# Token tiles requested between modulation slabs, and a new order of single units in a two-layer trunk

**Trace summary.** How to read it: one execution, slowest core, us unless ns; L and a number is a source line. 1 busy time by engine, 2 the same in 40 slices (tenths; PEclk the granted TensorE clock), 3 DMA queues, 4 the chain that set the end, 5 groups by cost and what they waited for, 6 DMA issues and landing times.

```text
span 1151.5 us, 11913 instructions
## 1 busy us (share of the span) xinstructions
PE 1105.1 (96%) x4259; PEld 593.2 (52%) x4259; DVE 593.3 (52%) x1235; ACT 362.1 (31%) x838; POOL 176.5 (15%) x168
## 2 busy tenths in 40 slices
PE   5999999899999999999999999999999999999988
PEld 1765555455554444555544444444455555556654
DVE  0456566576746376666410216511346654446776
ACT  1522112244422345444300112112234434334440
POOL 0301000098632200000000003300011210000000
PEclk9899999999999999999999999999999999999999
DMA  9914240457653101001003040222021030200001
GB/s 351 332 3 147 77 147 1 146 194 246 214 197 129 55 1 56 1 1 55 1 0 128 0 159 1 73 73 73 1 73 46 28 109 1 74 1 1 1 1 73
DMA packets 47345, 94.16 MB, mean 82 GB/s; under 512 B 2886, under 2 KB 4711, under 8 KB 47287
## 3 DMA queue, kind: packets, MB, share of 16 engines
q1 hardware_dynamic: 43701, 84.56, 21.0%
q10 hardware_dynamic: 3330, 8.67, 2.0%
q0 software_dynamic: 256, 0.18, 0.4%
HBM read 91.17 MB, written 2.23 MB: 81 GB/s over the span
## 4 chain that ended last, share of the span: by engine, by line
PE 90%; DVE 4%; SPq 2%; DMA 1%; ACT 1%; issue 1%; POOL 0%; DVEq 0%; ACTq 0%; POOLq 0%
PE ps L741 48%; PE ps L1004 10%; PE ps L932 7%; PE ps L1040 4%; PE ps L1062 4%; PE ps L904 3%; PE ps L951 2%; PE ps L916 2%; PE ps L983 2%; PE ps L1052 2%; PE ps L973 2%; PE ps L758 2%; DVE pool_mem L1199 1%; DMA xs_all<-in_x_dram 1%; PE ps L783 1%
## 5 line engine op out<-in xcount | busy, mean ns | idle before, releaser
L741 PE MATMUL ps<-ring,hT 128*128 128x512 f32 x736 | 320.5, 593 | 1.0 <-DVE hT L1183 1.0
L741 PEld LDWEIGHTS ps<-ring,hT 128*128 128x128 f32 x736 | 138.0, 190 | 165.4 <-issue 164.2
L741 PE MATMUL ps<-hT,ring 128*128 128x512 f32 (+1 forms) x512 | 172.2, 495 | 7.9 <-DVE pool_mem L1199 7.9
L741 PEld LDWEIGHTS ps<-hT,ring 128*128 128x128 f32 x512 | 98.6, 195 | 75.1 <-issue 67.6
L1821 POOL TENSOR_SCALAR stat<-stat 128x8 f32<-128x8 f32 (+3 forms) x52 | 20.4, 392 | 752.9 <-DVE stat L1379 237.5
L932 PE MATMUL ps<-ring,hT 128*128 128x512 f32 x192 | 88.9, 594 | 0.8 <-DVE pool_mem L1434 0.8
L1411 DVE TENSOR_REDUCE stat<-ps 128x1 f32<-128x768 f32 x64 | 60.9, 952 | 52.4 <-PE ps L1040 52.2
L1004 PE MATMUL ps<-ring,hT 128*128 128x512 f32 x192 | 85.7, 593 | 1.6 <-DMA ring<-in_ev_w_out_dram 1.6
L1478 DVE TENSOR_TENSOR pool_mem<-ps,pool_mem 128x512 f32<-128x512 f32 x36 | 24.8, 688 | 92.1 <-PE ps L1004 87.0
L1822 POOL TENSOR_TENSOR stat<-stat 128x8 f32<-128x8 f32 (+3 forms) x52 | 66.1, 1271 | 4.3
L1199 DVE SCALAR_TENSOR_TENSOR pool_mem<-ps,halftap,pool_mem 128x254 f32<-128x254 f32 (+3 forms) x96 | 59.1, 616 | 3.4
(11 more groups left out here) (202 smaller groups left out, 1439.2 us busy)
## 6 DMA issues: line engine op xcount, KB each, us to landing
ring<-in_mod_w_dram SPq DMA_DIRECT2D x10, 2048.0 KB, 8.0
ring<-in_od_w_in_dram SPq DMA_DIRECT2D x8, 2048.0 KB, 8.0
ring<-in_ev_w_in_dram SPq DMA_DIRECT2D x7, 2048.0 KB, 9.0
pool_mem<-la_rows_dram SPq DMA_DIRECT2D x24, 512.0 KB, 6.6
ring<-in_ev_w_out_dram SPq DMA_DIRECT2D x4, 1536.0 KB, 6.5
ring<-in_od_w_out_dram SPq DMA_DIRECT2D x2, 2048.0 KB, 8.0
ring<-in_mod_w_dram ACTq DMA_DIRECT2D x1, 2048.0 KB, 9.1
pool_mem<-in_mod_w_dram SPq DMA_DIRECT2D x1, 2048.0 KB, 20.4
```

The source lines that it names most:

```text
L741: mm = pe.matmul(bank[:, 0:width], lhs_of(k), rhs_of(k), start=(k == 0), stop=(k == count - 1))
```

**Old kernel.**

| what | value |
|---|---|
| median time of 3 runs | 1152.93 us (1152.9 to 1155.31) |
| profiled execution, its own time | 1153.43 us |
| its span | 1151.5 us |
| PE busy | 1105.1 us, 96% |
| DVE / ACT / POOL busy | 593.3 / 362.1 / 176.5 us |
| chain that ended last, share of PE | 90% |
| 0 to 33 us: PE busy, DMA share, rate | 16.03 us, 0.99, 359 GB/s |
| 33 to 60 us: PE busy, granted clock, DMA share | 27.00 us, 0.91, 0.93 |
| 86 to 290 us: PE busy, DVE busy | 195.90 of 204 us, 131.41 us |
| 560 to 720 us: PE busy, DVE busy | 157.47 of 160 us, 44.23 us |
| 1130 to 1152 us: PE busy | 16.82 of 22 us |
| one 128x1024 tile: square (ACT), inverse root (POOL), normalisation (DVE) | 1.06, 0.19 + 0.55, 0.75 us |

**Task.**

```
for li in range(2):
    shift, scale, gate = split(silu(c) @ mod_w[li] + mod_b[li], 3)     # the same for c_ctx
    hx = rms_norm(x, norm_w[li]) * (1 + scale) + shift                  # the same for ctx -> hc
    if li == 0:   # window attention beside a two-way state-space scan
        q, k, v, ga, z, xbc, dt = split(h @ ev_w_in)
        xbc = silu(depthwise_conv(xbc, conv_w, conv_b))                 # 5 taps
        y   = rms_norm(bidir_ssd(xbc, softplus(dt)) * silu(z), ssm_norm)
        out = concat([attention(q, k, v) * silu(ga), y]) @ ev_w_out
    else:         # differential attention
        q, k, v, g = split(h @ od_w_in)
        out = (rms_norm(diff_attend(q, k, v)) * silu(g)) @ od_w_out
    x = x + gate * out                                                  # ctx too after layer 0
```

**Change tried.** The first two token tiles are requested after the second modulation slab, ahead of the third and fourth. The transposes of a tile (`trp` on TensorE) become a stage apart from the eviction into `hT` (`trt`), and tiles 0 and 1 are transposed before the third modulation product; the transposed values wait in banks 2 to 5. The modulation rows of layer 0 are no longer summed to rows, copied and transposed; four small products per slab (`modpick`) write the summed columns straight into bank 6. In the convolution the small single units (`dt`, `mod`, `modsum`, `diag`) stand between a block's two products. Banks are given out by the first piece of a unit, and a unit in pieces holds its bank until its last piece. The y stages are spread over three pieces, ahead of the piece's product. One output slab is requested when half of the products of the unit that reads its place's former content for the last time are done. In layer 1 one product moves from the last head's turn to the place after its transposes.

```
+HALF_READ = ("opart", 0, T_ORDER[-1], O_PARTS // 2 - 1)
 def stages_layer0():
-    st += [("mod", 0, 0), ("mod", 0, 1), ("modsum", 0, 0), ("mod", 0, 2), ("modsum", 0, 1), ("mod", 0, 3)]
-    st += [("modsum", 0, 2), ("modsum", 0, 3), ("modcol", 0), ("norm", 0, 0), ("norm", 0, 1), ("trt", 0)]
+    st += [("mod", 0, 0), ("mod", 0, 1), ("modpick", 0), ("norm", 0, 0), ("norm", 0, 1), ("trp", 0), ("trp", 1)]
+    st += [("mod", 0, 2), ("modpick", 1), ("mod", 0, 3), ("modpick", 2), ("modpick", 3), ("modcol", 0), ("trt", 0)]
     for t in range(2, NT + 2):
         st += [("norm", 0, t)] if t < NT else []
-        st += [("trt", t - 1)] if t <= NT else []
+        st += [("trt", t - 1)] if t == 2 else [("trp", t - 1), ("trt", t - 1)] if t <= NT else []
         st += [("kvdt", t - 2)]
...
-        st += [("xbc", f, 1), ("xbc", f, 0)]
-        if n >= 1 and conv_order[n - 1] not in (10, 11):
-            st.append(("xtr", conv_order[n - 1]))
+        st.append(("xbc", f, 1))
...
         if n - 1 in early:
             st.append(("modsum",) + early[n - 1])
+        if 5 <= n < 5 + NT:
+            st.append(("diag", n - 5))
+        st.append(("xbc", f, 0))
+        if n >= 1 and conv_order[n - 1] not in (10, 11):
+            st.append(("xtr", conv_order[n - 1]))
...
-        if 5 <= n < 5 + NT:
-            st.append(("diag", n - 5))
...
         if late:                                    # pieces of z
-            parts[1].append(late.pop(0))
-            parts[3] += late
-            late = []
+            for j in range(1, 4):
+                parts[j].insert(0, late.pop(0))
...
             if late:                                # pieces of out0
-                parts[1].append(late.pop(0))
-                parts[-1] += late
-                late = []
+                for j in (1, 3, 5):
+                    parts[j].insert(0, late.pop(0))
...
-        now = [fill.pop(0) for _ in range(1 + (n in (1, 2, 3, 9, 31)))]
+        now = [fill.pop(0) for _ in range(1 + (n in (1, 2, 3, 9)))]

+def unit_banks():
+    bank, turn = [None] * len(UNITS), [None] * len(UNITS)
+    last, turns, held = [-2, -1, -3], [0, 0, 0], set()
+    for n, s in enumerate(STAGES):
+        u = {"zpart": ("z",), "opart": ("out0",)}.get(s[0], (s[0],)) + (s[1:3] if s[0] in ("zpart", "opart") else s[1:])
+        if u not in UNIT:
+            continue
+        m = UNIT[u]
+        if bank[m] is None:
+            bank[m] = min((b for b in range(3 if m in THREE_BANKS else 2) if b not in held), key=lambda b: last[b])
...
+            held.add(bank[m])
+        if s == u:
+            held.remove(bank[m])
+    return bank, turn

 # SyncE
-            for part in range(1, 4):
+            load_slab(SLAB_NO[("mod", 0, 1)])
+            for t in range(2):
+                load_tile(t)
+            for part in (2, 3):
                 load_slab(SLAB_NO[("mod", 0, part)])
             load_slab(SLAB_NO[("kvdt",)])
-            for t in range(NT):
...
+            for t in range(2, NT):
+                load_tile(t)
...
+                if stage == HALF_READ:
+                    sp.wait_ge(half_read, 1)
+                    load_slab(HALF_SLAB)

 # TensorE
+                elif kind == "modpick":
+                    wait_done(pe, ("mod", 0) + a)
+                    for j in range(4):
+                        col = 2 * (4 * a[0] + j)
+                        mm = pe.matmul(ps[:, 6, col:col + 2], mod_part0[:, a[0] % 2, j * P:(j + 1) * P], pick,
+                                       start=(col == 0), stop=True, skip_group_check=True)
+                    mm.then_inc(pick_ready, 1)
...
-                elif kind == "trt":
+                elif kind == "trp":
                     t = a[0]
                     pe.wait_ge(xhat_ready, t + 1)
```

More of the change, by code:

```diff
@@ L286 @@
                "k1", "v1", "q1", "g1", "hq", "hk", "pv1", "otr", "out1a", "out1b", "out1")
-UNITS = [s for s in STAGES if s[0] in UNIT_STAGES]
+UNITS = [s for s in STAGES if s[0] in UNIT_STAGES and s != ("modcol", 0)]
 UNIT = {s: n for n, s in enumerate(UNITS)}
@@ L290 @@
 THREE_BANKS = range(UNIT[("kvdt", 0)], max(UNIT[s] for s in UNITS if s[0] == "diag") + 1)
[L291 to L298, removed]
+def unit_banks():
[8 more added lines that the diff above has]
+            bank[m] = min((b for b in range(3 if m in THREE_BANKS else 2) if b not in held), key=lambda b: last[b])
+            turn[m] = turns[bank[m]]
+            turns[bank[m]] += 1
+            last[bank[m]] = n
+            held.add(bank[m])
+        if s == u:
+            held.remove(bank[m])
+    return bank, turn
+UNIT_BANK, UNIT_TURN = unit_banks()
 def slabs_of(stage):
@@ L343 @@
     LANDED.append(_landed[_p])
+HALF_SLAB = SLAB_NO[("out0", 1, 1)]
+assert PLACE[HALF_SLAB] == PLACE[SLAB_NO[("out0", 0, 0)]]
 def ordinal(kinds):
@@ L481, in build @@
         mod_blk = carve(S0 + 4608, P)[0:32, :]
-        mod_rows0 = carve(S0, 2 * D)[0:2, :]
         edges_f32 = carve(2 * P, 2 * P)
@@ L547, in build @@
         tri_in, edge_in, row2_in, xt_ready = sem("tri_in"), sem("edge_in"), sem("row2_in"), sem("xt_ready")
+        half_read = sem("half_read")
+        pick_ready, modc_done = sem("pick_ready"), sem("modc_done")
         xt_done = [sem(f"xt_done{n}") for n in range(2)]
@@ L601, in wait_done @@
             eng.wait_ge(unit_done[UNIT_BANK[n]], UNIT_TURN[n] + 1)
[L603 to L606, removed]
         def bank_of(stage):
@@ L682, in load_slab, with load_tile @@
                     sp.dma_start(dst, slab_source(key)).then_inc(arrived, 16)
-            for part in range(1, 4):
+            def load_tile(t):
+                src = x_in[t * P:(t + 1) * P, :] if t < NX else ctx_in[(t - NX) * P:(t - NX + 1) * P, :]
+                sp.dma_start(xin[:, t, :], src).then_inc(x_in_s[t], 16)
+            load_slab(SLAB_NO[("mod", 0, 1)])
+            for t in range(2):
+                load_tile(t)
+            for part in (2, 3):
                 load_slab(SLAB_NO[("mod", 0, part)])
             load_slab(SLAB_NO[("kvdt",)])
-            for t in range(NT):
-                src = x_in[t * P:(t + 1) * P, :] if t < NX else ctx_in[(t - NX) * P:(t - NX + 1) * P, :]
-                sp.dma_start(xin[:, t, :], src).then_inc(x_in_s[t], 16)
+            for t in range(2, NT):
+                load_tile(t)
             sp.dma_start(rows2[0:ROW_CONVB, :], ins["ev_conv_w"][0].rearrange("a (k p) -> (a k) p", p=P)
@@ L709, in _ @@
                                  ).then_inc(e_in[n % 4], 16)
+                if stage == HALF_READ:
+                    sp.wait_ge(half_read, 1)
+                    load_slab(HALF_SLAB)
                 for n in FREED.get(UNIT.get(stage), []):
+                    if n == HALF_SLAB:
+                        continue
                     sp.wait_ge(unit_ready, UNIT[stage] + 1)
@@ L790, in _ @@
                 elif kind == "modcol":
[L791 to L798, removed]
+                    if a[0] == 1:
                         pe.wait_ge(mod_rows, 16)
@@ L1007, in _ @@
                         mm.then_inc(unit_ready, 1)
+                    elif stage == HALF_READ:
+                        mm.then_inc(half_read, 1)
                 elif kind in ("k1", "v1", "q1", "g1"):
@@ L1145, in _ @@
                     layer = a[0]
-                    wait_unit(dve, stage)
                     cols = mod_cols.rearrange("p (r n) -> p r n", r=2)
-                    V.tensor_tensor(cols, bank_of(stage)[:, 0:32].rearrange(
-                                        "p (n r) -> p r n" if layer == 0 else "p (r n) -> p r n", r=2),
-                                    vec1[:, ROW_MODB + 16 * layer:ROW_MODB + 16 * (layer + 1)].unsqueeze(1)
-                                    .to_broadcast([P, 2, 16]), ALU.add).then_inc(done_sem(stage), 1)
-                    wait_done(dve, stage)
+                    if layer == 0:
+                        dve.wait_ge(pick_ready, 4)
+                        sums = ps[:, 6, 0:32].rearrange("p (n r) -> p r n", r=2)
+                    else:
+                        wait_unit(dve, stage)
+                        sums = bank_of(stage)[:, 0:32].rearrange("p (r n) -> p r n", r=2)
+                    V.tensor_tensor(cols, sums,
+                                    vec1[:, ROW_MODB + 16 * layer:ROW_MODB + 16 * (layer + 1)].unsqueeze(1)
+                                    .to_broadcast([P, 2, 16]), ALU.add).then_inc(
+                                        modc_done if layer == 0 else done_sem(stage), 1)
+                    if layer == 0:
+                        dve.wait_ge(modc_done, 1)
+                    else:
+                        wait_done(dve, stage)
                     gains = gain_cols.rearrange("p (r n) -> p r n", r=2)
@@ L1208, in _ @@
                     dve.wait_ge(conv_tanh, n + 1)
-                    wait_done_upto(dve, ("xbc", f, 0))
+                    for part in (1, 0):
+                        wait_done(dve, ("xbc", f, part))
                     src = conv[:, ((at("xbc", f, 1) // 2)) % 3, :]
```

(10 more changed lines are left out.)

**Outcome.** The kernel now needs 0.58% more time.

The changed kernel took 1160.41 us, median of 4 runs (1159.59 to 1160.72), beside 1153.29 us (1152.9 to 1155.31, 4 runs) for the kernel before: a ratio of 1.0058 with a 95% interval of 1.0043 to 1.0073. It is slower by 0.6%. The profiled executions have spans of 1157.8 and 1151.5 us.

The account below looks back on a forecast made before the run. TensorE's idle time was taken to bound the end, the opening loads the start. Gains of 3.2 + 2.5 + 4 + 1.3 + 0.5 = 11.5 us, of which 9 kept, gave 1144 us, range 1138.5 to 1149.5.

Parts of the forecast that it names:

- The step that failed first: Convolution: single units between a block's two products spread VectorE's work, removing 2.5 of 7.9 us of TensorE's waits for taps.
- The slower way that it named: Convolution: single units queued on VectorE between the taps double the 7.9 us; with y waits about 1167 us; slower 0.03.
- The second: Y transposes: spread between pieces, banks chosen by their start, they lose 4 of 5.3 us of waits for the gate's eviction.
- The feared wait for square, inverse root and normalisation: Y transposes, coming earlier, wait about 2.6 us at all six tiles, 15.6 us lost; part of the slower case, chance 0.03.
- The start: Opening loads: two token tiles ahead of the third slab; first k/v product at 33.4 not 36.58; about 3.2 us reach the end.
- The output slab and the end: Output slab requested half a unit earlier saves 1.3 of 1.6 us; one more product before the last head's transposes saves 0.5.

**Why the prediction was wrong.**

A time of 1144 us was forecast, 9 us less than before, and slower was given a chance of 0.03; measured were 7 us more.

*The main cause.* The change puts one or two small units between a convolution block's two products, and the rotation of two or three PSUM banks, the places that products are written to, then hands the main-token product, in four of twelve blocks, the bank of the same block's context product. TensorE waits there until VectorE has applied the convolution's taps to the context product, and these queue behind the taps of the block before. With the new order kept and that one bank excluded, the kernel took 1145.35 instead of 1160.41 us, and TensorE's waits for the taps fell from 11.2 to 0.5 us. Of the 14.83 us by which the convolution became shorter, 9.70 were idle time of TensorE and 5.13 busy time, the products that had run at a lower clock after a wait. That this run comes so near to the forecast 1144 is luck: the convolution gave 9.3 us against the kernel before, where 2.5 were counted, and the y transposes lost 4 where 4 were counted as won.

*The step that failed first*: the single units "spread VectorE's work", so 2.5 of 7.9 us of waits for the taps would go. Those waits grew to 11.2 us, and the convolution became 5.53 us longer. The forecast asked which engine has how much work between two products, and did not work out which bank each product would get. The slower way that it named, single units queued on VectorE between the taps, was not it either: with the same queue and other banks the wait went. The order itself is good, and better than was thought: with the bank excluded the convolution takes 157.86 us, 9.3 less than the 167.16 before. The Trainium skill says (Perfetto Trace Analysis, section Matmuls) that independent products should rotate through different PSUM banks so that one's eviction overlaps the next one's products; this trace agrees, 10.7 us of waits standing where the rotation came back too soon.

*The second*: 4 us of the 5.3 us of waits of the y transposes (those of the scan's gated result) would go, since transposes are spread and banks chosen by their start. They grew to 8.1 us and the stretch by 3.95. A unit in pieces now holds its bank to its last piece, so both halves of y share the other one, and the second waits for the eviction of the first. With the y stages alone put back the kernel took 1155.38 us. That shows what their new places cost; that it is the shared bank rests on the trace, where five of the six tiles wait for just that eviction. The feared wait for square, inverse root and normalisation does not appear in the waits at all.

*The start*: 3.2 us were forecast by moving the transfers. The first k/v product did begin 2.73 us earlier (33.85, forecast 33.4), so the sum of loads, copy, small products and eviction held. But it took 5.81 us instead of 4.80, at a granted clock of 0.71 instead of 0.85, and 1.72 us reached the convolution. This term was over-sized mainly for lack of the clock: the forecast passed the whole gain on to the end and took that product's length as fixed. The size is also uncertain: in the four traces with the new start the convolution begins 0.4 to 2.1 us earlier than in the one trace of the kernel before, and that product takes 5.51 to 6.71 us.

*The output slab and the end*: the slab's wait was to shrink by 1.3 us; it is gone, and 1.72 us were won there: right. One product moved ahead of the last head's transposes was to give 0.5 us; from the slab to the end of the span 0.31 were won, and only 0.22 of them in the last head's turn, under half of the forecast. Both are read from two traces, and no run had either alone.

*What the sum left out*: TensorE's clock. Three times in the changed kernel's convolution, twice in that of the kernel before, products right after a wait ran partly at the lower of two levels, 1.2 instead of 2.4 GHz (granted clock 0.50 from 216 to 218 us, after the longest wait), and each time 1.7 us more were lost.

**What to carry to other kernels.**

When buffers are given out in rotation by the order of work, a new order is a new assignment: write down who gets which bank, and whose eviction it must await, before costing the order by engine work. Two units from the same block should not share a bank if the evicting engine is a block behind, and a unit that holds its bank over many pieces leaves the units between it one bank fewer. A change that looks harmful may be a good one with one bad assignment: here one line turned 0.6% slower into 0.8% faster.

**What the runs showed of the hardware.**

That a wait of two or three microseconds can be paid for twice was not expected. After waits of 2.87 and 3.59 us a main-token product of the convolution, 7.10 us elsewhere, took 8.80, and the granted clock of the ten microseconds around it was 0.83. The clock did not fall in the wait itself: with a wait of 2.29 us that ended at 104.64 it was 1.00 from 101 to 106 us, 0.51 from 106 to 108, and 1.00 again from 110 to 117. The length of the wait alone did not decide: in the same kernel a wait of 1.97 us left the next product at 7.10 us, while in the kernel before, waits of 1.96 and 1.89 us were each followed by the two products of a block taking 12.24 us together in place of 10.5. What does decide stays open. The Trainium skill says (TensorE: Matmul & The Clock Gate, section What's actually happening) that the clock has a throttled default and that activity releases it; the windows agree, 1.00 over the convolution without the waits and 0.97 with them.
